# The additive part of a chunked recurrence step stays in the PSUM bank that the step's product is summed onto

**Trace summary.** How to read it: one execution, slowest core, us unless ns; L and a number is a source line. 1 busy time by engine, 2 the same in 40 slices (tenths; PEclk the granted TensorE clock), 3 DMA queues, 4 the chain that set the end, 5 groups by cost and what they waited for, 6 DMA issues and landing times.

```text
span 1149.7 us, 31303 instructions
## 1 busy us (share of the span) xinstructions
PE 1058.3 (92%) x13698; PEld 749.3 (65%) x13699; DVE 707.6 (62%) x1547; ACT 227.9 (20%) x480; POOL 328.4 (29%) x330
## 2 busy tenths in 40 slices
PE   7999998968899999999999999999999999999995
PEld 6877886746643576766666666666666666666652
DVE  0889968888675969645585554545554455454326
ACT  2156411222465120100111001110011100111014
POOL 2000100000000013344454444444444444444412
PEclk9999998988789999999999999999999999999998
DMA  7222131420454385799999999999999999999633
GB/s 214 74 56 55 55 93 24 108 87 5 161 195 158 130 324 223 280 374 359 364 366 365 372 368 340 376 349 368 357 348 365 350 352 368 348 368 346 141 100 149
DMA packets 92039, 282.64 MB, mean 246 GB/s; under 512 B 22553, under 2 KB 49690, under 8 KB 67062
## 3 DMA queue, kind: packets, MB, share of 16 engines
q1 hardware_dynamic: 74685, 243.55, 57.3%
q0 software_dynamic: 16272, 33.84, 11.9%
q10 hardware_dynamic: 944, 3.24, 0.8%
HBM read 260.93 MB, written 36.25 MB: 258 GB/s over the span
## 4 chain that ended last, share of the span: by engine, by line
PE 65%; DVE 8%; issue 4%; ACT 2%; DMA 1%; POOLq 0%; DVEq 0%; SPq 0%
PE ph L2378 33%; PE ph L2406 19%; PE ph L1542 2%; PE ph L1560 2%; DVE w_exp L176 1%; PE pz_late L1583 1%; PE ph L1683 1%; DMA scr_f<-arena,row 1%; PE pz_late L1500 1%; PE pz_late L1501 1%; DVE w_exp L2355 0%; DVE w_exp L2343 0%; PE pt L933 0%; PE ph L1431 0%; PE pst L1535 0%
## 5 line engine op out<-in xcount | busy, mean ns | idle before, releaser
L2378 PEld LDWEIGHTS ph<-arena,w_exp 128*64 128x64 f32 x8192 | 353.5, 138 | 110.1 <-issue 108.0
L2378 PE MATMUL ph<-arena,w_exp 128*64 128x96 f32 x8192 | 390.3, 248 | 36.0 <-issue 29.7
L2406 PE MATMUL ph<-w_exp,arena 128*96 128x512 f32 x512 | 235.1, 602 | 1.5 <-DVE arena L2396 1.5
L977 POOL DMA_INDIRECT x_area<-scr_x,piece_row x192 | 203.4, 1059 | 83.0 <-issue 57.6
L2433 POOL DMA_INDIRECT scr_f<-arena,row x63 | 92.9, 1475 | 281.7 <-PE ph L2378 237.3
L523 PE MATMUL pz<-w_exp 128*128 128x260 f32 x672 | 157.0, 391 | 0.3 <-ACT w_exp L335 0.3
L2406 PEld LDWEIGHTS ph<-w_exp,arena 128*96 128x96 f32 x512 | 78.3, 163 | 110.6 <-issue 102.1
L523 PEld LDWEIGHTS pz<-w_exp 128*128 128x128 f32 x672 | 128.6, 194 | 23.0 <-issue 2.7
L2424 DVE TENSOR_SCALAR arena<-ph,row_weight 96x512 f32<-96x512 f32 x64 | 47.8, 747 | 137.7 <-PE ph L2406 137.7
L2394 DVE TENSOR_TENSOR arena<-arena,ph 128x192 f32<-128x192 f32 x64 | 22.5, 352 | 166.5 <-ACT arena L2387 166.5
L2387 ACT ACTIVATE arena<-ph 128x192 f32<-128x192 f32 x64 | 21.1, 330 | 485.0 <-PE ph L2378 461.3
(11 more groups left out here) (394 smaller groups left out, 1014.3 us busy)
## 6 DMA issues: line engine op xcount, KB each, us to landing
w_exp<-in_exp_up_dram SPq DMA_DIRECT2D x64, 1024.0 KB
w_exp<-in_exp_down_dram SPq DMA_DIRECT2D x64, 1024.0 KB
w_exp<-in_exp_gate_dram SPq DMA_DIRECT2D x64, 1024.0 KB
w_exp<-in_w_in_dram SPq DMA_DIRECT2D x22, 512.0 KB, 3.9
w_exp<-in_x_prompt_dram SPq DMA_DIRECT2D x8, 512.0 KB, 5.0
w_exp<-in_w_out_dram SPq DMA_DIRECT2D x2, 2048.0 KB, 11.6
w_exp<-scr_f SPq DMA_DIRECT2D x8, 512.0 KB, 5.7
x_area<-scr_x,piece_row POOLq DMA_INDIRECT x192
```

The source lines that it names most:

```text
L977: nc.gpsimd.indirect_dma_start(m.x_pieces[:, s, r, :], None, m.scr_x1.rearrange("t (q c) -> (t q) c", q=QUADS), bass.IndirectOffsetOnAxis( ...
L2378: last = nc.tensor.matmul(pgu[64 * half:64 * half + 64, s % 2, (2 * part + j) * CAP:(2 * part + j + 1) * CAP], w[job.slot][:, k, f0:P * ha ...
L2406: last = nc.tensor.matmul(pyl[0:CAP, c, :], hid[:, s % 2, j, :], m.expert_down[job.slot][:, j, c * 512:(c + 1) * 512], start=(j == 0), sto ...
```

**Starting point.**

| what | value |
|---|---|
| time, median of 3 runs | 1155.6 us (1153.38 to 1157.11) |
| time of the profiled execution | 1151.72 us |
| its span | 1149.7 us |
| recurrence, first to last state operation | 236.7 to 322.9 us |
| TensorE busy, whole span | 1058.3 us (92%) |
| VectorE busy, whole span | 707.6 us (62%) |
| ScalarE busy, whole span | 227.9 us (20%) |
| mean granted TensorE clock | 0.973 |

**Computes.**

```python
def wkv_scan(s0, r, w, k, v, a, b):
    # S_t = S_{t-1} diag(w_t) + (S_{t-1} a_t) b_t^T + v_t k_t^T ;  y_t = S_t r_t
    def step(s, inp):
        r_t, w_t, k_t, v_t, a_t, b_t = inp
        sa = jnp.einsum("bhvk,bhk->bhv", s, a_t)
        s = s * w_t[:, :, None, :] + sa[..., None] * b_t[:, :, None, :] + v_t[..., None] * k_t[:, :, None, :]
        return s, jnp.einsum("bhvk,bhk->bhv", s, r_t)
```

**Modification.**

`add` is formed chunk by chunk (`adds_of`) in one of two PSUM areas in turn, opened by a product of zeros over the whole area; the step's product is summed onto it there and a second product of zeros closes the group. VectorE adds the sum in one operation. ScalarE's copy of `add` and VectorE's addition of it are left out. The areas are found by moving half of the solved values (`p_solved`) to the bank that holds the outputs, so their copies are in two parts each, and centring and outputs wait for them. VectorE's read corrections (`add_reads`) now stand behind the work dealt out to the step.

```diff
@@ recur_and_mix: areas
-        moves = place(m, m.AT_KR + 6 * DC, SETS, 2, 2, CT * N)
+        moves = place(m, m.AT_KR + 6 * DC, SETS, 2, CT * N)
+        zeros = place(m, m.AT_KR + 6 * DC + SETS * 2 * CT * N, CT * N // 2).bitcast(BF16)
...
-        p_solved = ph[:, 1, :].rearrange("p (h w n) -> p h w n", h=H, w=2)
+        by_kind = lambda ap: ap.rearrange("p (h w n) -> p h w n", w=2, n=N)
+        SOLVED = ((slice(0, 4), by_kind(ph[:, 1, 0:DC])), (slice(4, 6), by_kind(pt[:, 0, DC // 2:DC])), (slice(6, 8), by_kind(pt[:, 1, DC // 2:DC])))
...
-        p_add = py[:, :, DC // 2:DC].rearrange("p c (i n) -> p c i n", i=CT)
+        p_step = (pst_bank[:, 0:CT * N], ph[:, 1, DC:DC + CT * N])
@@ TensorE
                 def moves_of(g):
...
-                    if j >= 2:
-                        pe.wait_ge(centred, ORDER.index(j - 2) + 1)
-                    for i in range(CT):
-                        for h in (2 * i, 2 * i + 1):
-                            hc = slice(h * N, (h + 1) * N)
-                            for c, q in enumerate(pair):
-                                nc.tensor.matmul(p_add[rows(h), c, i, :], m.k_rows[q, j, hc], m.v_rows[q, j, hc], start=True, stop=False)
-                        for h in (2 * i, 2 * i + 1):
-                            hc = slice(h * N, (h + 1) * N)
-                            for c, q in enumerate(pair):
-                                last = nc.tensor.matmul(p_add[rows(h), c, i, :], m.by_head[q, j, h, B_ROWS], w2[q, j % 2, hc],
-                                                        start=False, stop=True)
                     last.then_inc(move_done, 1)
+
+                def adds_of(n):
+
+                    j, c = n // CM, n % CM
+                    q, out = slice(L * c, L * (c + 1)), p_step[n % 2]
+                    pe.wait_ge(w2_taken, j + 1)
+                    if n == 0:
+                        pe.wait_ge(zeros_ready, 1)
+                    nc.tensor.matmul(out, zeros[:, 0:P], zeros[:, 0:CT * N], start=True, stop=False)
+                    for h in range(H):
+                        hc = slice(h * N, (h + 1) * N)
+                        nc.tensor.matmul(out[rows(h), h // 2 * N:(h // 2 + 1) * N], m.k_rows[q, j, hc], m.v_rows[q, j, hc], start=False, stop=False)
+                    for h in range(H):
+                        hc = slice(h * N, (h + 1) * N)
+                        nc.tensor.matmul(out[rows(h), h // 2 * N:(h // 2 + 1) * N], m.by_head[q, j, h, B_ROWS], w2[q, j % 2, hc], start=False, stop=False)
 
                 def step(n):
...
-                        last = nc.tensor.matmul(pst[rows(h), i, :], move, state[rows(h), n % RING, i, :], start=True, stop=True)
+                        nc.tensor.matmul(p_step[n % 2][rows(h), i * N:(i + 1) * N], move, state[rows(h), n % RING, i, :], start=False, stop=False)
+                    last = nc.tensor.matmul(p_step[n % 2], zeros[:, 0:P], zeros[:, 0:CT * N], start=False, stop=True)
                     last.then_inc(step_done, 1)
...
                 moves_of(0)
+                adds_of(0)
                 moves_of(1)
                 for n in range(NCH):
                     j, c = n // CM, n % CM
                     step(n)
+                    if n + 1 < NCH:
+                        adds_of(n + 1)
@@ ScalarE
+                def copy_kind(out, kind):
+
+                    nc.scalar.copy(out[:, 0:DC // 2].rearrange("p (h n) -> p h n", n=N), solved_first[:, :, kind, :])
+                    return nc.scalar.copy(out[:, DC // 2:DC].rearrange("p (b h n) -> p b h n", b=2, n=N), solved_second[:, :, :, kind, :])
...
                 def copy_moves(g):
...
-                    nc.scalar.copy(by_tile(moves[:, g % SETS, :, 0, :]), p_keep[:, :, :, 0:N])
-                    nc.scalar.copy(by_tile(moves[:, g % SETS, :, 1, :]), p_add).then_inc(move_taken, 1)
+                    nc.scalar.copy(moves[:, g % SETS].rearrange("p c (i n) -> p c i n", i=CT), p_keep[:, :, :, 0:N]).then_inc(move_taken, 1)
@@ VectorE
                 def centre(pos):
...
                         dve.wait_ge(y_done, i + 1)
+                        dve.wait_ge(w2_taken, min(i + 3, TM))
...
                     ch.link(tt(new, old, m.chunk_decay[:, :, n:n + 1].broadcast_to([P, CT, N]), ALU.mult))
-                    dve.wait_ge(move_taken, n // 2 + 1)
-                    ch.link(tt(new, new, moves[:, (n // 2) % SETS, n % 2, 1].rearrange("p (i n) -> p i n", i=CT), ALU.add))
-                    if c == 3 and j + 1 < TM:
-                        add_reads(2 * j + 2)
-                    if c == 0 and j >= 1:
-                        add_reads(2 * j + 1)
...
                     if n in SUM:
                         squares(SUM[n])
+                    if c == 3 and j + 1 < TM:
+                        add_reads(2 * j + 2)
+                    if c == 0 and j >= 1:
+                        add_reads(2 * j + 1)
                     dve.wait_ge(step_done, n + 1)
-                    tt(new, new, pst[:], ALU.add).then_inc(state_ready, 1)
+                    tt(new, new, p_step[n % 2].rearrange("p (i n) -> p i n", i=CT), ALU.add).then_inc(state_ready, 1)
```

More of the change, by code:

```diff
@@ L1066, in recur_and_mix @@
         p_push = ph[:, 1, 0:DC]
-        p_solved = ph[:, 1, :].rearrange("p (h w n) -> p h w n", h=H, w=2)
+        by_kind = lambda ap: ap.rearrange("p (h w n) -> p h w n", w=2, n=N)
+        SOLVED = ((slice(0, 4), by_kind(ph[:, 1, 0:DC])), (slice(4, 6), by_kind(pt[:, 0, DC // 2:DC])), (slice(6, 8), by_kind(pt[:, 1, DC // 2:DC])))
+        p_solved = lambda q, h: next(ap[q, h - hs.start, :, :] for hs, ap in SOLVED if hs.start <= h < hs.stop)
+        solved_first = SOLVED[0][1]
+        solved_second = pt[:, :, DC // 2:DC].rearrange("p b (h w n) -> p b h w n", w=2, n=N)
         py = pt
@@ L1072, in recur_and_mix @@
         p_keep = pm[:, :, 0:CT * (N + L)].rearrange("p c (i n) -> p c i n", i=CT)
-        p_add = py[:, :, DC // 2:DC].rearrange("p c (i n) -> p c i n", i=CT)
+        p_step = (pst_bank[:, 0:CT * N], ph[:, 1, DC:DC + CT * N])
         p_out = py[:, :, 0:DC // 2].rearrange("p two (i c) -> p two i c", i=CT)
-        p_sum = ph[:, 1, :]
+        p_mean, p_var = ph[:, 0, :], ph[:, 1, :]
         w_out = m.w_out_half
@@ L1134, in recur_and_mix @@
         tails_stored = [sem(f"tails_stored{b}") for b in range(2)]
+        zeros_ready = early_sem("zeros_written")
         push_done = early_sem("push_done")
@@ L1414, in solve @@
                             q, hc = slice(L * c, L * (c + 1)), slice(h * N, (h + 1) * N)
-                            last = nc.tensor.matmul(p_solved[q, h, :, :], m.inverse[q, H * j + h, :], two(m.a_rows[q, j, hc], pushed[q, hc]),
+                            last = nc.tensor.matmul(p_solved(q, h), m.inverse[q, H * j + h, :], two(m.a_rows[q, j, hc], pushed[q, hc]),
                                                     start=True, stop=True)
@@ L1424, in moves_of @@
                         pe.wait_ge(w1_taken, j + 1)
-                        pe.wait_ge(w2_taken, j + 1)
                     if g >= 1:
@@ L1430, in moves_of @@
                         for c, q in enumerate(pair):
-                            nc.tensor.matmul(p_keep[rows(h), c, h // 2, :], w1[q, h * N:(h + 1) * N], m.by_head[q, j, h, B_KEEP],
+                            last = nc.tensor.matmul(p_keep[rows(h), c, h // 2, :], w1[q, h * N:(h + 1) * N], m.by_head[q, j, h, B_KEEP],
                                              start=True, stop=True)
-                    if j >= 2:
-                        pe.wait_ge(centred, ORDER.index(j - 2) + 1)
-                    for i in range(CT):
-                        for h in (2 * i, 2 * i + 1):
-                            hc = slice(h * N, (h + 1) * N)
-                            for c, q in enumerate(pair):
-                                nc.tensor.matmul(p_add[rows(h), c, i, :], m.k_rows[q, j, hc], m.v_rows[q, j, hc], start=True, stop=False)
-                        for h in (2 * i, 2 * i + 1):
-                            hc = slice(h * N, (h + 1) * N)
-                            for c, q in enumerate(pair):
-                                last = nc.tensor.matmul(p_add[rows(h), c, i, :], m.by_head[q, j, h, B_ROWS], w2[q, j % 2, hc],
-                                                        start=False, stop=True)
-                    last.then_inc(move_done, 1)
+                    last.then_inc(move_done, 1)
+                def adds_of(n):
[11 more added lines that the diff above has]
+                        nc.tensor.matmul(out[rows(h), h // 2 * N:(h // 2 + 1) * N], m.by_head[q, j, h, B_ROWS], w2[q, j % 2, hc], start=False, stop=False)
                 def step(n):
@@ L1453, in step @@
                         i = h // 2
-                        move = moves[rows(h), g % SETS, n % 2, 0, i * N:(i + 1) * N]
-                        last = nc.tensor.matmul(pst[rows(h), i, :], move, state[rows(h), n % RING, i, :], start=True, stop=True)
+                        move = moves[rows(h), g % SETS, n % 2, i * N:(i + 1) * N]
```

(32 more changed lines are left out.)

**Effect.** Run time stayed within half a per cent, up by 0.39%.

The changed kernel took 1158.72 us, the median of 34 runs (1153.63 to 1164.54), against 1154.63 us for the kernel before in 34 runs beside them (1148.52 to 1161.46): ratio 1.0039, 95% interval 1.0025 to 1.0053. By this ratio it is 4.5 us slower (the medians differ by 4.1 us); 5 us faster was forecast.

The account below looks back on a forecast made before the run. VectorE was taken to set the recurrence's pace until step 10, later more often TensorE and ScalarE. Terms: 6.4 + 2 + 1.6 + 1.2 - 2.3 - 1.6 - 1.6 = 5.7 us, taken as 5: 1150.5 us, range 1146 to 1156.

Parts of the forecast that it names:

- the additions: VectorE's sixteen additions of `add` in the recurrence, one per step, go; each 0.42 us, about 0.46 with its gap.
- a wait at step 4: VectorE's 1.63 us wait for ScalarE's copies at step 4 goes, read corrections standing behind the taps: 1.6 us gained.
- two waits ahead of the first step: VectorE's waits of 2.00 and 0.93 us for ScalarE's copies before the first step: 2 us gained.
- 14 of the 16 additions on the path, 6.4 us: In the recurrence, 14 of VectorE's sixteen removed additions were counted as on the path: 6.4 us gained.
- the wait of centring, 2.3 + 1.6 us: Centring waits for ScalarE's copies of solved values sharing the outputs' bank: 2.3 us lost at step 6, 1.6 at step 10.
- the zeros, 1.6 us: Two products with zeros per step lengthen TensorE's share: 0.1 us each, seen on half of the steps, 1.6 us lost.
- The rival that was named: TensorE becomes the bound at the lower clock, zero and additive products delaying it, plus two centring waits: 1160 us; slower: 0.11.

**Why the prediction was wrong.**

**The main cause.** What is left of the change pays; two things that came along with it cost more. First, half of the solved values moved to the PSUM bank that holds the outputs, so VectorE's centring (it takes the mean off the outputs and stands ahead of the state addition) waits for a solve on TensorE and its copies on ScalarE. That wait alone, put as one line into the kernel before, made it 3.9 us slower (ratio 1.0034, interval 1.0015 to 1.0053). Second, the 32 products of zeros that open and close the sums lengthen TensorE's share of every step. With both taken out of the changed kernel (centring behind the state addition, no zeros) it took 0.9965 of the time before (0.9942 to 0.9988), 4 us faster. The changed kernel itself is at 1.0039, so the two hold 8.5 us between them, the intervals leaving some 3 us either way. The 4 us that are left were not taken apart: the additions that are gone, the read corrections that now stand behind the taps, and the copies that are gone share them.

**They hide each other.** Centring moved alone gave back 2.5 us (1.0017), the zeros removed alone 1.5 us (1.0026); together 8.5 us. Each of the three figures has an interval of about 3 us either way, so that neither part is clear of nothing when taken alone, and both together are. That the whole is more than the parts (8.5 against 4.0) is itself uncertain by about 4.5 us, but the traces speak for it. Once centring doesn't hold the state back, VectorE waits for TensorE's step (4.13 us at step 9 with centring moved), and the zeros are on the path: without the wait, removing them is worth 6.0 us (1.0017 to 0.9965). With the zeros gone, the wait is worth 7.0 us (1.0026 to 0.9965); both figures are uncertain by 3 to 4 us.

**Right: the additions, as long as VectorE set the pace.** The forecast counted 0.46 us for each addition and 1.6 us for a wait at step 4 that the new order avoids. From the state addition of step 0 to that of step 4 the recurrence went from 26.84 to 23.41 us; four additions and the wait are 3.45 us. In part this is luck: the wait of 1.63 us is missing from the trace of the kernel before with centring's wait put in, which is the same code up to there; its recurrence took 25.25 us to step 4. The 2 us credited for two waits ahead of the first step fit too: counted from the start of VectorE's work in the stage, the first state addition came 2.78 us sooner, one addition included.

**Wrong: 14 of the 16 additions on the path, 6.4 us.** The trace of before did not bear the 14 out. In its chain of waits (the work that ended last, followed back from release to release) the addition stands at eight of the sixteen steps: 0, 1, 2, 5, 6, 7, 13 and 14. At step 5 TensorE's product ended at 273.52 us, 0.10 us ahead of the state addition that needed it, and at step 9 VectorE already waited 0.28 us, so there was next to nothing to gain at either. Behind step 4 TensorE sets the pace for most of the stretch in the changed kernel. VectorE, lighter by one operation per step, stood idle for 3.28 us ahead of step 5's state addition and for 6.85 us ahead of step 9's, where a tile's outputs, the products that prepare the next solve (the push) and a transposition stand between two steps on TensorE. Even with centring moved and the zeros gone, the stretch from step 4 to step 15 took 54.33 us, against 53.30 us before: none of the additions saved there shows. The forecast took step by step what VectorE had to do, and not what TensorE had to do between the same two state additions.

**Too small: the wait of centring, 2.3 + 1.6 us.** It measured 3.48 and 3.01 us, 6.5 us in sum. The forecast compared the old end of the solved values' copies (the second started at 275.94) with the old time at which centring could start, and left out that the additive products of the next step, 1.2 us with their opening zeros, stand ahead of the solve in the changed order: at step 6 these 1.2 us are the difference. With them moved behind the solve the waits were still 3.29 and 2.02 us; TensorE's solve was slower in that trace at the first. Nor did it see that the wait is open to whatever delays the solve: with a pause of TensorE and a slower solve in one trace it was 5.75 us.

**Too small: the zeros, 1.6 us.** An estimate of 0.1 us each on half of the steps stood in the sum. The chain of waits of the changed kernel shows them at step 5 and, at a granted clock of 0.50, at step 7; the closing one is L1464, the opening one L1447, L1450 and L1453 are the additive products: start us, us, what.

```profile
271.25 0.22 PE ph L1464
271.46 0.11 PE pst L1447
271.57 0.61 PE pst L1450 x16
272.18 0.47 PE pst L1453 x16
...
281.51 0.33 PE ph L1464
281.84 0.21 PE pst L1447
```

The closing one, which VectorE waits for, holds the chain for 0.22 or 0.33 us, the opening one for 0.11 or 0.21: 0.33 to 0.54 us per step, 5 to 9 us over 16 steps if all were on the path. Doubling them took the ratio from 1.0039 to 1.0089, 5.8 us; taking them out gave 1.5 us with the wait in place and 6.0 us without it.

**Not in the forecast: the additive products take twice as long.** The same additive products (64 in the trace per pair of chunks) were interleaved between the two chunks before; now those of one chunk stand by themselves. Before, at the upper clock, they took 0.97 us per pair in the chain of waits, from the first row here to the end of the last:

```profile
229.06 0.12 PE pt L1439 x8
...
229.88 0.16 PE pt L1443 x8
```

In the changed kernel they take 1.08 us per chunk at the upper clock (the rows of L1450 and L1453 above), 2.16 us per pair: 1.2 us more, about 9.5 us over eight pairs if all were on the path. The faster kernel without zeros and with centring moved still has this, which may be why none of the additions saved behind step 4 shows there. No run put the old order back, so neither its price nor its reason is shown.

**The rival that was named came true in kind.** The way to the other side in the forecast was that TensorE becomes the bound at the lower clock, with the two waits on top: 1160 us. The time was 1158.72 us. That the two numbers are so near is luck, as no sum stood behind the 1160; but TensorE as the bound and the two waits are what the runs showed (what the clock added they did not), and this way had too little of the chance, 0.11.

**What the clock did.** Busy times by stretch of the kernel before; the columns are the stretch and its length, the busy time of TensorE, its weight loads, VectorE, ScalarE and GpSimd, each with its number of instructions, then the granted clock, the share of the DMA engines and GB/s.

```profile
290.00:320.00 30.00, 23.23 (x600) 16.85 (x589) 20.78 (x42) 14.33 (x40) 0.83 (x4) 0.76 0.47 154
320.00:340.00 20.00, 19.87 (x239) 10.62 (x240) 15.51 (x23) 11.41 (x35) 0.00 (x0) 0.76 0.60 174
```

The same two stretches of the changed kernel:

```profile
290.00:320.00 30.00, 27.82 (x600) 19.83 (x595) 14.35 (x29) 11.82 (x37) 0.83 (x4) 0.67 0.47 154
320.00:340.00 20.00, 20.00 (x485) 13.35 (x482) 15.74 (x25) 9.26 (x28) 0.00 (x0) 0.98 0.39 116
```

In the changed kernel TensorE idled for 2.49 us behind step 6, because centring held the state back, and then ran at the lower level (1.2 GHz; granted clock 0.50 from 280 to 296 us) from step 7 on, through outputs that took 5.6 us. At the end it ran at the upper one (2.4 GHz), which is where the 2.84 us come from that it won between the last step and the variance sums: outputs 3.4 us instead of 5.1, the gates' products ahead of them 2.0 instead of 4.0. Over the whole stage (228 to 340 us) the granted clock was 0.80 before and 0.82 after the change. So the clock moved time about, and its mean gives no reason for the loss; no run held it fixed, so its share is not separated.

**The areas.** The wait is there because centring reads the bank that the solve writes. The Trainium skill (PSUM — Partial Sum Buffer, PSUM bank collisions raise a hardware error) tells to guard PSUM by bank and quadrant, not by address; no run here shows a collision. The Trainium skill (PSUM — Partial Sum Buffer, The four PSUM rules) states that the first product with the start flag clears the written marks of the whole bank on its quadrants, so that later products without the flag overwrite. By that rule the opening zeros aren't needed; the kernels without them are built so, at ratios of 1.0026 with the wait in place and 0.9965 with centring moved behind the state addition.

**What to carry to other kernels.**

Before an operation is taken off one engine, add up for each step what every other engine does between the same two points; the credit ends where the next engine's sum is the longer one, here at step 5 of 16. A move of a buffer to another PSUM bank adds waits between operations that share no data; look for what stands behind the waiter (here the state addition), and put the waiter behind it. Products of zeros at every step of a serial loop have a price (6.0 us for 32 of them here, once nothing else held the state back, within 4 us): let the first and the last real product open and close the sum. When an order of products is changed, time the products in both orders before counting on the old figure.

**What the runs showed that was not expected.**

A wait of one line that adds no work cost as much in the kernel before (1.0034) as the whole change (1.0039). Two losses that measured 2.5 and 1.5 us when one was removed at a time measured 8.5 us together, each within some 3 us. The same additive products took 0.97 us for two chunks when these alternate and 2.16 us chunk by chunk, at the upper clock.
